# First expert and projection loads re-cut, a third projection on unscaled tokens, ten weight places, down weights in column halves, TensorE fills and the last adds reordered

## The diff under test

- The first block of `w_in` and the tokens are loaded in alternating pieces: a quarter of the block, two of eight channel groups of tokens, again both, then the other four groups, then the other half of the block. The first two column blocks of the projection are multiplied together, channel group by channel group.
- The third column block reads the tokens before their normalisation (`xn`) and is scaled after it; the scaled tokens (`h_t`) are first read by the fourth. Fewer warming matmuls stand at the start (14 for 22). VectorE's softplus steps move behind the second convolution block.
- The two spare places are used from the start of the expert stream, as places three and four of a cycle of ten for the first 24 loads, and the ring of eight takes over from there; the tenth load no longer waits for `split_copy`. Small tiles move to make room.
- `w_down` is packed so that a load holds one column half and four row groups instead of two row groups and both column halves. The last three loads of every second pair come in two halves each with a semaphore of its own.
- Two and five warming matmuls are put ahead of the last token rows and the first gather. The transposes of the gate weights stand inside the up loop.
- At the end, the root's table is loaded ahead of the last copies on ScalarE, the first of the last five adds is multiplied before the last two down loads, and the half sums come after three adds.

```diff
-ORDER = (4, 5, 6, 7, 0, 1, 2, 3)
-SPARES = (4, 9)
+WIDE = 10
+EXTRA = (2, 3)
+WIDE_SLOT = {0: 4, 1: 5, 4: 6, 5: 7, 6: 0, 7: 1, 8: 2, 9: 3}
+ORDER = (6, 7, 0, 1, 2, 3, 4, 5)
...
-def ring_place(n, start=False):
-
-    m = n - len(SPARES)
-    if start:
-        m = n - sum(n > spare for spare in SPARES)
-    return ORDER[m % RING], m // RING
+def ring_place(n):
+
+    slot = ORDER[n % RING]
...
-        MOE = 7040
-        assert o <= MOE
-        rs, o = at(MOE, [2, P])
-        rs_tail, o = at(o, [1, P])
-        vc, o = at(o, [B_S, P])
+        rs, o = at(o, [2, P])
...
-            for half, sem in enumerate((s.xa_loaded, s.xb_loaded)):
-                k = slice(KB // 2 * half, KB // 2 * (half + 1))
+            head = blocks[:, trunk_slot(0), :]
+            for part, sem in enumerate((s.head_loaded0, s.head_loaded1)):
+                c, k = slice(2 * COLS * part, 2 * COLS * (part + 1)), slice(2 * part, 2 * part + 2)
+                eng.dma_start(head[:, c], w_in[0][:, c]).then_inc(sem, 16)
                 eng.dma_start(x_raw[:, k, :], x_cols[:, k, :]).then_inc(sem, 16)
+            eng.dma_start(x_raw[:, KB // 2:, :], x_cols[:, KB // 2:, :]).then_inc(s.xr_loaded, 16)
+            eng.dma_start(head[:, 4 * COLS:], w_in[0][:, 4 * COLS:]).then_inc(block_full[trunk_slot(0)], 16)
 
...
-                if n == 2 * PAIR_LOADS - 1:
+                if n > 2 * PAIR_LOADS - 4:
                     eng.dma_start(dst[:, 0:SLOT // 2], src[:, 0:SLOT // 2]).then_inc(full, 16)
-                    eng.dma_start(dst[:, SLOT // 2:SLOT], src[:, SLOT // 2:SLOT]).then_inc(s.half_full, 16)
+                    eng.dma_start(dst[:, SLOT // 2:SLOT], src[:, SLOT // 2:SLOT]).then_inc(half_full[n - 2 * PAIR_LOADS + 3], 16)
                 else:
                     eng.dma_start(dst, src).then_inc(full, 16)
 
...
-                slot = ring_place(n, True)[0]
-                dst, full = ring[:, slot, :], ring_full[slot]
-                if n == SPARES[0]:
-                    dst, full = extra[0], s.extra_full0
-                elif n == SPARES[1]:
-
-                    eng.wait_ge(s.split_copy, 6 * KB)
-                    dst, full = extra[1], s.extra_full1
-                elif RING // 2 <= n < SPARES[1]:
-
-                    eng.wait_ge(s.wout_used, 2 * slot + 2)
-                elif n > SPARES[1]:
-
-                    eng.wait_ge(s.ring_used, n - 9 if n < 14 else n - 8 if n < 18 else n - 7)
+                pos = n % WIDE
+                if pos in EXTRA:
+                    dst, full = extra[EXTRA.index(pos)], extra_full[EXTRA.index(pos)]
+                else:
+                    dst, full = ring[:, WIDE_SLOT[pos], :], ring_full[WIDE_SLOT[pos]]
+                if n >= WIDE:
+
+                    eng.wait_ge(s.ring_used, n - WIDE + 1)
+                elif pos not in EXTRA and WIDE_SLOT[pos] < RING // 2:
+
+                    eng.wait_ge(s.wout_used, 2 * WIDE_SLOT[pos] + 2)
                 expert_dma(n // PAIR_LOADS, n, dst, full)
-                if n == 14:
+            for n in range(2 * PAIR_LOADS):
+                slot = ring_place(n)[0]
+                eng.wait_ge(s.ring_used, 2 * PAIR_LOADS + n - (WIDE if n < RING else RING) + 1)
+                expert_dma(2 + n // PAIR_LOADS, n, ring[:, slot, :], ring_full[slot])
+                if n == RING:
 
                     scale = norm_final.rearrange("(o d) -> o d", o=1)
                     eng.dma_start(norm_b, scale.to_broadcast([P, D])).then_inc(s.fnorm_loaded, 16)
                     for half in range(2):
                         eng.dma_start(norm_t[64 * half:64 * half + 64, :],
...
+            act(stat[:, 15:16], eps[:, :], ACT.Exp)
+            eng.dma_start(keep[:, :], c_in[:, 0:C_KEEP]).then_inc(s.consts_loaded, 16)
+
+            def x_scale(k):
+                act(xn[:, k, :], x_raw[:, k, :], ACT.Copy, scale=vec[:, NRM + k:NRM + k + 1]).then_inc(s.xn_a, 1)
+
+            eng.wait_ge(s.rows_loaded, 16)
+            eng.wait_ge(s.head_loaded0, 32)
+            x_scale(0)
+            eng.wait_ge(s.sp_step, 3)
+            act(sm[:, 8:16], sm[:, 0:8], ACT.Exp).then_inc(s.sp_exp, 1)
+            eng.wait_ge(s.head_loaded1, 32)
+            x_scale(2)
+            act(sq[:, 0:KB // 2, :], x_raw[:, 0:KB // 2, :], ACT.Square).then_inc(s.sq_done, 1)
+            eng.wait_ge(s.xr_loaded, 16)
+            for k in range(KB // 2, KB):
+                x_scale(k)
             act(stat[:, 12:13], eps[:, :], ACT.Sqrt)
-            eng.dma_start(keep[:, :], c_in[:, 0:C_KEEP]).then_inc(s.consts_loaded, 16)
-
-            eng.wait_ge(s.rows_loaded, 16)
...
             act(stat[:, 14:15], eps[:, :], ACT.Sqrt)
 
             def square(step, x, n, col):
@@ -755,6 +788,8 @@
                 act(junk[0:n, NB * step:NB * (step + 1)], x, ACT.Square, accum_out=stat[0:n, col:col + 1])\
                     .then_inc(s.squares, 1)
 
+            yd_copy(PAIRS - 1, 0)
+            yd_copy(PAIRS - 1, 1)
             square(0, x_tok[:, 0, 0:NB], P, 0)
...
-            keep_warm(22, bank[7])
+            keep_warm(14, bank[7])
...
+            w = blocks[:, trunk_slot(0), :].rearrange("p (k c) -> p k c", k=KB)
+            for k in range(KB):
+                if k == 0:
+                    eng.wait_ge(s.head_loaded0, 32)
+                elif k == 2:
+                    eng.wait_ge(s.head_loaded1, 32)
+                elif k == 4:
+                    eng.wait_ge(block_full[trunk_slot(0)], 16)
+                if k in (1, 3):
+                    eng.wait_ge(s.xn_v, (k + 1) // 2)
+                else:
+                    eng.wait_ge(s.xn_a, k // 2 + 1 if k < 4 else k - 1)
+                for n in range(2):
+                    m = mm(proj_bank(n)[:, 0:T], w[:, k, P * n:P * (n + 1)], xn[:, k, :], start=(k == 0), stop=(k == KB - 1))
+                    if k == KB - 1:
+                        m.then_inc(s.proj_done, 1)
+                if k == KB - 2:
+                    norm_sum()
+
+            for n in range(2, 2 * N_WIN):
...
-                    if n == 0:
-                        eng.wait_ge(s.xn_v if k % 2 else s.xn_a, k // 2 + 1)
-                    elif n == 2 and k % 4 == 0:
-                        eng.wait_ge(s.h_ready, k // 4 + 1)
+                    if n == 3 and k % 2 == 0:
+                        eng.wait_ge(s.h_ready, k // 2 + 1)
                     m = mm(proj_bank(n)[:, 0:T - lo], w[:, k, P * (n % 2):P * (n % 2) + P],
-                           (xn if n < 2 else h_t)[:, k, lo:T], start=(k == 0), stop=(k == KB - 1))
+                           (xn if n == 2 else h_t)[:, k, lo:T], start=(k == 0), stop=(k == KB - 1))
                 m.then_inc(s.proj_done, 1)
-                {0: norm_sum, 1: lambda: None, 2: after_kv, 3: keys_major}.get(n, lambda: None)()
+                {2: after_kv, 4: keys_major}.get(n, lambda: None)()
...
             for m in range(KB):
                 out_block(m)
+            keep_warm(2, bank[0])
             token_rows(KB - 1)
...
 
+                    keep_warm(5, bank[7])
                     slot_rows(q, 5)
                     gather(q, (0, 1), 6).then_inc(s.first_gather, 1)
...
-                eng.wait_ge(s.weight_oh, q + 1)
-                eng.wait_ge(s.yd_ready, 2 * q)
-                if first:
-
-                    eng.wait_ge(s.flag_ready, 1)
-                for t in range(3):
-                    n = P if t < 2 else B_S
-                    tr = eng.transpose(bank[4][:, P * t:P * t + n], gw[u][0:n, t, :], ident[0:n, 0:n])
-                tr.then_inc(s.gwt_tr, 1)
+                        eng.wait_ge(s.weight_oh, q + 1)
+                        eng.wait_ge(s.yd_ready, 2 * q)
+                        if first:
+                            eng.wait_ge(s.flag_ready, 1)
+                        for t in range(3):
+                            n = P if t < 2 else B_S
+                            tr = eng.transpose(bank[4][:, P * t:P * t + n], gw[u][0:n, t, :], ident[0:n, 0:n])
+                        tr.then_inc(s.gwt_tr, 1)
 
                 eng.wait_ge(s.gwt_ready, q + 1)
                 biases(4, 6, 4)
-                if last:
-                    keep_warm(6, bank[0])
-                for fp in range(KB // 2):
-                    if fp % 2 == 0:
-                        eng.wait_ge(s.yt_ready, 2 * q + (fp // 2 + 1))
-                    w = full(u, UP_LOADS + fp, it).rearrange("p (c e j n) -> p c e j n", c=2, e=2, j=2)
-                    for c in range(2):
-                        if u == 1 and fp == KB // 2 - 1 and c == 1:
-                            eng.wait_ge(s.half_full, 16 * it + 16)
-                        for j in range(2):
-                            for e in range(2):
-                                f = 2 * fp + j
-                                m = mm(bank[4 + c][64 * e:64 * e + 64, :], y_t[:, f, 64 * e:64 * e + 64],
-                                       w[:, c, e, j, :], start=False, stop=(f == KB - 1), skip_group_check=True)
```

(138 more changed lines are left out.)

145 lines of the change are left out of this document (58 added, 87 removed).

## The program it belongs to

```python
h = rmsnorm(xp, norm_mix[l])
xr, q, k, v, g_rnn, g_attn = split_in(h, w_in[l])          # w_in (1024, 4352)
y_rnn, h_last = rg_lru(causal_conv(...), ...)
y_attn = window_attend(...)
xp = xp + merge_branches(y_rnn, y_attn, g_rnn, g_attn, w_out[l])   # w_out (2048, 1024)
xp = xp + moe(rmsnorm(xp, norm_ffn[l]), ...)
...
def run(args):                       # one block of tokens, expert e
    xb, e = args
    z = xb @ w_up[e] + b_up[e]       # w_up[e] (1024, 2048), float32
    x_glu = jnp.minimum(z[:, ::2], 7.0)
    x_lin = jnp.clip(z[:, 1::2], -7.0, 7.0)
    y = x_glu * jax.nn.sigmoid(1.702 * x_glu) * (x_lin + 1.0)
    return y @ w_down[e] + b_down[e] # w_down[e] (1024, 1024)
...
y = rmsnorm(xp, norm_final)
```

## Where the time went without the edit

| | |
|---|---|
| time, median of 3 runs | 1165.78 us (1164.85 to 1165.88) |
| time of the profiled execution | 1167.68 us |
| its span | 1165.9 us |
| mean granted TensorE clock | 0.995 |
| busy PE / DVE / ACT / POOL | 1121.5 / 305.7 / 228.2 / 34.0 us |
| moved by DMA | 438.63 MB, mean 376 GB/s |
| chain that ended last | PE 58%, DMA 34%, DVE 4%, ACT 2% |

### Its profile

How to read it: one execution, slowest core, us unless ns; L and a number is a source line. 1 busy time by engine, 2 the same in 40 slices (tenths; PEclk the granted TensorE clock), 3 DMA queues, 4 the chain that set the end, 5 groups by cost and what they waited for, 6 DMA issues and landing times.

```text
span 1165.9 us, 15036 instructions
## 1 busy us (share of the span) xinstructions
PE 1121.5 (96%) x5794; PEld 497.7 (43%) x5796; DVE 305.7 (26%) x766; ACT 228.2 (20%) x640; POOL 34.0 (3%) x69
## 2 busy tenths in 40 slices
PE   8999999999999999999999999999999999999997
PEld 5687778843333333333333333323232323232322
DVE  5465543031121312212121212121212121212022
ACT  2564363421010202020101011101010101010102
POOL 0100012210000000000000000000000000000000
PEclk9999999999999999999999999999999999999999
DMA  9643636779999999999999999999999999999995
GB/s 362 210 178 109 188 105 264 319 297 409 424 428 427 428 426 427 429 428 428 427 428 429 429 427 429 427 429 428 428 429 429 427 428 429 428 426 428 427 428 202
DMA packets 39375, 438.63 MB, mean 376 GB/s; under 512 B 6576, under 2 KB 8896, under 8 KB 10416
## 3 DMA queue, kind: packets, MB, share of 16 engines
q1 hardware_dynamic: 38568, 436.17, 90.0%
q10 hardware_dynamic: 768, 1.94, 0.5%
HBM read 436.79 MB, written 2.41 MB: 377 GB/s over the span
## 4 chain that ended last, share of the span: by engine, by line
PE 58%; DMA 34%; DVE 4%; ACT 2%; issue 1%; SPq 0%; DVEq 0%; ACTq 0%
PE bank L1130 21%; DMA ring<-in_w_up 21%; DMA ring<-in_w_down 12%; PE bank L1168 12%; PE bank L930 8%; PE bank L975 5%; PE bank L1079 3%; PE bank L1058 2%; PE bank L1009 1%; PE bank L1090 1%; DMA ring<-in_w_in 1%; PE bank L815 1%; PE bank L1082 1%; DVE area L1551 1%; PE bank L1055 0%
## 5 line engine op out<-in xcount | busy, mean ns | idle before, releaser
L1130 PE MATMUL bank<-ring,area 128*64 128x512 f32 x2032 | 461.3, 598 | 17.1 <-DMA ring<-in_w_up 17.1
L1130 PEld LDWEIGHTS bank<-ring,area 128*64 128x64 f32 x2032 | 136.3, 137 | 315.9 <-issue 261.0
L1168 PE MATMUL bank<-ring,area 128*64 128x512 f32 x1008 | 230.0, 598 | 2.4 <-DMA ring<-in_w_down 2.4
L930 PE MATMUL bank<-ring 128*128 128x264 f32 (+1 forms) x544 | 131.4, 397 | 2.2 <-DMA ring<-in_w_in 2.0
L1539 DVE TENSOR_TENSOR x_tok<-x_tok,bank 128x512 f32<-128x512 f32 x60 | 41.3, 688 | 324.3 <-PE bank L1079 324.3
L1168 PEld LDWEIGHTS bank<-ring,area 128*64 128x64 f32 x1008 | 67.2, 136 | 124.3 <-issue 117.2
L698 ACT ACTIVATE area<-area 128x256 f32<-128x256 f32 x64 | 24.7, 412 | 459.5 <-DVE area L1551 459.5
L930 PEld LDWEIGHTS bank<-ring 128*128 128x128 f32 x544 | 102.2, 192 | 26.3 <-issue 4.6
L1576 DVE TENSOR_TENSOR area<-area 128x1024 f32<-128x1024 f32 x15 | 18.4, 1225 | 239.5 <-ACT area L708 239.5
L1079 PE MATMUL bank<-area 128*128 128x512 f32 x128 | 71.5, 643 | 0.0
L975 PE MATMUL bank<-area,ring 128*128 128x264 f32 x256 | 59.0, 389 | 0.0
(11 more groups left out here) (253 smaller groups left out, 614.9 us busy)
## 6 DMA issues: line engine op xcount, KB each, us to landing
ring<-in_w_up SPq DMA_DIRECT2D x127, 2048.0 KB, 31.0
ring<-in_w_down SPq DMA_DIRECT2D x55, 2048.0 KB, 31.8
ring<-in_w_in SPq DMA_DIRECT2D x17, 1024.0 KB, 7.1
ring<-in_w_down SPq DMA_DIRECT2D x16, 1024.0 KB, 31.6
ring<-in_w_out SPq DMA_DIRECT2D x8, 1024.0 KB, 5.0
area<-in_w_up SPq DMA_DIRECT2D x1, 2048.0 KB, 26.5
area<-in_w_down SPq DMA_DIRECT2D x1, 2048.0 KB, 7.6
ring<-in_x_cols SPq DMA_DIRECT2D x2, 560.0 KB, 4.6
```

The source lines that it names most:

```text
L930: m = mm(proj_bank(n)[:, 0:T - lo], w[:, k, P * (n % 2):P * (n % 2) + P], (xn if n < 2 else h_t)[:, k, lo:T], start=(k == 0), stop=(k == K ...
L1130: m = mm(bank[2 * h + n][64 * e:64 * e + 64, :], xe[:, k, 64 * e:64 * e + 64], w[:, kk, e, NB * n:NB * (n + 1)], start=False, stop=(k == K ...
L1168: m = mm(bank[4 + c][64 * e:64 * e + 64, :], y_t[:, f, 64 * e:64 * e + 64], w[:, c, e, j, :], start=False, stop=(f == KB - 1), skip_group_ ...
```

## A guess before measuring

The weight stream was taken to set the end from the first expert matmul on, so reaching the experts sooner counts. 1 (places) + 5 (start) + 1 (fills) + 2.8 (end) = 9.8 us off 1165.8: 1156.0 us, range 1151.5 to 1161.5.

## Timing with the edit

About level: a run takes 0.41% less time than it did.

The changed kernel takes 1161.28 us (median of 5 runs, 1160.91 to 1161.84) against 1165.78 us (5 runs, 1164.85 to 1167.98): the ratio is 0.9959, with a 95% interval of 0.9948 to 0.9971. That is 4.5 us faster; 9.8 us and 1156.0 us had been forecast.

A forecast was written before the change was run, and what follows sets the result against it.

The forecast's parts named there:

- The weight stream sets the end.: From the first expert matmul on, the stream moves 428 GB/s without pause; 16 pairs of 25.2 MB take about 941 us.
- The start brings 6 us, of which I keep 5.: Start of the projection: with pieces, the third column block follows two blocks ending near 14 us, about 6 us sooner, 5 kept.
- Fills keep the clock up, 1 us.: Warming matmuls ahead of the first gather: four groups take 0.64 us there against 0.34 later, worth 1 us.
- Ten places give 1 us, for small dips later.: Expert weight stream: ten places from the outset only fill sooner, the eleventh load still waits for TensorE; 1 us.
- At the end 2.5 to 3 us.: Kernel's end: half loads give 0.5 us, the 1.28 us table load leaves the path, an early first add takes about 1 us more.
- The strongest way to a slower time: Expert pairs: column halves or moved transposes raise TensorE's 55.7 us past the stream's 58.8, end near 1170 us; slower 0.04.

## Looking back

### Why the prediction was only partly right

The changed kernel is 4.5 us faster (1161.28 against 1165.78 us), where 9.8 us were forecast and 1156.0 us named; the direction was right, the size twice too large. The main cause of the gain is that TensorE reaches the experts sooner, by a better start, and that the stream of expert weights, which runs at its full rate, passes this on: the new start alone, put into the kernel before, took 1163.01 us beside 1165.55 us, or 2.5 us less. Two smaller parts came out when they were taken out of the changed kernel one at a time: with the first of the last adds back behind all down matmuls the kernel took 1162.65 us, 1.4 us more, and with the tenth weight load late again 1162.58 us, 1.3 us more. The three add up to 5.2 us where the whole is 4.5 us, so they overlap, or the spread of about 1 us between launches of one kernel hides the rest.

The milestones, each from one profile. The kernel before has two, of launches at 1167.68 us and 1164.6 us, 2.1 us above and 1.0 us below its usual 1165.6 us:

| us | before, first | before, second | new start alone | after |
|---|---|---|---|---|
| third column block starts | 19.46 | 18.26 | 16.43 | 15.13 |
| first expert matmul | 245.94 | 243.30 | 241.29 | 239.59 |
| last down matmul ends | 1153.1 | 1149.95 | 1148.1 | 1147.7 |
| span | 1165.9 | 1162.7 | 1160.9 | 1159.1 |

One part of the lead at the first expert matmul is no part of the start. The change also holds GpSimd's last subtractions of the token split back until VectorE has made the first gather's selection matrix:

```diff
...
+                    if i and m == KB - 1:
+                        eng.wait_ge(s.gather_oh, 1)
...
```

TensorE waits for that matrix. The timeline of VectorE and GpSimd there, in the second profile of the kernel before and then in the changed kernel:

```profile
240.01 1.07 DVE L1517 TENSOR_TENSOR area<-keep,rank_m 128x384 bf16<-128x384 f32 x1
240.00 0.67 POOL L475 TENSOR_TENSOR area<-area,h_tok 128x256 f32<-128x256 f32 x1
```

```profile
236.75 0.56 DVE L1576 TENSOR_TENSOR area<-keep,rank_m 128x384 bf16<-128x384 f32 x1
237.48 0.67 POOL L490 TENSOR_TENSOR area<-area,h_tok 128x256 f32<-128x256 f32 x1 [0.88 <-DVE area L1576]
```

VectorE's operation took 1.07 us in all three profiles without that wait (two of the kernel before, one with the new start alone) and 0.56 us in all five with it (the changed kernel and four variants of it), and the stretch from the third column block to the first expert matmul was 225.0 us in the second profile of before and 224.9 us with the new start alone, against 224.3 to 224.5 us in the five. No run had this line alone.

Point by point:

- "The weight stream sets the end." Right. From 400 to 1140 us it moves 427 to 428 GB/s in every profile, and with the new start alone a lead of 2.0 us at the first expert matmul was still 1.8 us after 900 us of experts. In the last pair of the changed kernel it no longer holds: TensorE's last wait for a load ends at 1130.91 us, and the 16.8 us from there to the end of the down matmuls are its own work and one wait of 0.85 us for ScalarE.
- "The start brings 6 us, of which I keep 5." This is the term that failed most. The forecast let the third column block of the kernel before start at 20.54 us, the end of VectorE's scaling of both halves; but it reads the first half first and started at 19.46 us, which the timeline has. That execution, moreover, had the clock at 0.50 from 12 to 14 us and a first block of 5.73 us where the second took 4.04 us; the second starts the third block at 18.26 us. On the other side, the first matmuls of the changed kernel start at 7.04 us, not at 5.5: the first pieces land at 6.27 us and ScalarE still has to scale 0.54 us. The pieces also arrived at a lower rate: from 2 to 8 us the changed kernel moved 273 GB/s and the kernel before 373 GB/s. Two blocks then take about 8 us of TensorE with no wait. So 15.13 against 18.26 us is 3.1 us, not 6, and in four variants of the changed kernel with the same start it was 2.6 to 3.1 us. By the first expert matmul the lead was 3.7 us; about 0.5 us of that is the GpSimd wait above, which the forecast did not have.
- "Fills keep the clock up, 1 us." Wrong for the fills (the warming matmuls). The four groups of gather matmuls ahead of the first expert took 0.64 us each in one profiled execution of the kernel before; in its second they took 0.34 us without the new fills. With both new fills taken out, the changed kernel took 1160.69 us, and its first expert matmul stood at 239.53 against 239.59 us. The Trainium skill, "TensorE: Matmul & The Clock Gate", Part 1, says that a lack of work halves TensorE's clock and that work brings it back. The trace of the first execution agrees in the level (granted clock 0.50 from 243 to 245 us, and gathers at nearly twice their time). But TensorE had waited 1.46 us before the gathers in both executions, and the second had 1.00 there in the same program. A fall of the clock may still be part of a common launch of the kernel before: of 16 launches, 11 had a mean granted clock of 0.996 or 0.997 and took 1165.5 to 1166.2 us, 5 had 0.998 and took 1163.9 to 1165.35 us, while the changed kernel had 0.998 or 0.999 in all five, and without the fills 0.998 in all four. What in the change would keep it up was not shown; in 19 other launches of the kernel before the two groups overlap.
- "Ten places give 1 us, for small dips later." The size is right by luck, the reason isn't. The forecast took the ten places of the kernel before for full when the first expert matmul began, but in its profiles the tenth load was issued only 3.0 and 1.6 us before that matmul. The eleventh load waits for TensorE either way, but where the tenth is late, it stands in the eleventh's way: with the tenth late again, the stream was at 332 GB/s from 180 to 260 us instead of 340, 1.5 us of data, and the time was 1.3 us longer.
- No step of the forecast had a loss in the long stream. The lead over the second profile of before falls from 3.7 us at the first expert matmul to 2.2 us at the last down matmul. The rate from 400 to 1140 us is 427 instead of 428 GB/s, about 1.7 us of stream, and most of that is due to the three loads of every second pair that come as two halves: with one halved load it is 428, and 0.5 MB less, or 1.2 us, are left at 1140 us. Yet the time with one was 1161.67 us, where the changed kernel's five launches took 1160.91 to 1161.84 us: with one halved load TensorE has its last wait for a load at 1134.96 us and 12.6 us to go from there, and cannot use the earlier bytes.
- "At the end 2.5 to 3 us." Too much. From the last down matmul to the end of the span it is 12.8 us in the second profile of before and 11.4 us after: 1.4 us. The table load did leave the chain. The Trainium skill, "ScalarE: Activation LUTs", What ACT_TABLE_LOAD costs, measures about 1283 ns for the load, and the trace agrees with 1.28 us. But VectorE's adds had been running beside it. With the table load early and the first add behind all down matmuls again, the stretch is 12.8 us and the adds stand on the chain, so taking the table load off it gave nothing without the early add; the early add gives the 1.4 us, because only then does the chain of adds begin sooner.
- "The strongest way to a slower time", TensorE's pair rising past the stream's, did not come: a pair took 54.96 us after (345.44 to 400.40 us, the first up matmuls of two pairs) against 55.74 us before (353.24 to 408.98 us), and the stream 58.8 us.

In sum: 6 us sooner at the first expert matmul were forecast (5 from the start, 1 from the fills), 3.7 came; the stream was to add 1 us and took back 1.5; the end was to give 2.8 us and gave 1.4. That makes 3.6 us of the 9.8, as the two spans of 1162.7 and 1159.1 us have it. The largest step that failed is the start, 5 us in the sum and about 3 us by the traces: it was read from a launch that stood 1.9 us above the median, and from the wrong moment in it, and its own first matmuls were set too early. The medians are 4.5 us apart and the spans 3.6 us, because the second launch of the kernel before is about 1 us faster than its median. Which stage makes a common launch of it that much longer has no profile and stays open; the lower granted clock of most of the 16 launches points to a stretch at half clock.

### What to carry to other kernels

When a stream of weights at full rate follows a compute-bound stage, the stage's savings arrive at the end nearly one for one, so size them at the milestone where the stream takes over, and from more than one launch: here two of one program stood 2.6 us apart at that point. Before pricing a saving that takes an operation off the chain, look at what ran beside it: here 1.28 us of table load hid VectorE's adds, and the end moved only with the first add started sooner. Put extra work ahead of the last loads where the matmuls wait for bytes: 1.1 us of the early add's matmuls cost nothing there.

### What the runs showed of the hardware

The stream does not stop at once: the mean busy share of the 16 DMA engines fades. In the changed kernel with the first add put back, the last 5 us, in steps of 1 us:

```profile
1141.00:1142.00 1.00, 0.76 (x4) 0.34 (x6) 0.00 (x0) 0.00 (x0) 0.00 (x0) 1.00 0.89 369
1142.00:1143.00 1.00, 1.00 (x6) 0.14 (x2) 0.00 (x0) 0.00 (x0) 0.00 (x0) 1.00 0.73 303
1143.00:1144.00 1.00, 0.46 (x4) 0.20 (x4) 0.00 (x0) 0.00 (x0) 0.00 (x0) 1.00 0.51 213
1144.00:1145.00 1.00, 1.00 (x6) 0.29 (x4) 0.00 (x0) 0.00 (x0) 0.00 (x0) 1.00 0.26 107
1145.00:1146.00 1.00, 0.66 (x4) 0.00 (x0) 0.00 (x0) 0.00 (x0) 0.00 (x0) 1.00 0.04 16
```

The busy share fell over about 4 us, and the last half load was seen as landed at 1146.14 us. The 1.0 MB of these five windows would take 2.4 us at 428 GB/s, to 1143.4 us, so a forecast of the end by bytes over rate comes out 2.8 us too early here.

Three smaller observations stand beside it. One program had its first column block at 5.73 us with a granted clock of 0.50 in part of it, and at 4.04 us in another launch with 1.00, after nearly the same idle time (1.97 and 1.90 us). With the first loads cut into pieces the DMA engines moved 262 to 278 GB/s from 2 to 8 us in six profiles, against 373 and 379 GB/s with whole blocks and halves of the tokens. And VectorE's first operation for the gather took 1.07 us with GpSimd's subtractions running beside it, and 0.56 us with GpSimd waiting for it.
